# Mixer score levels computed in 32x32 and 64x64 blocks instead of full 128x128 tiles

### What does this kernel compute?

```python
log_f = logaddexp(log(lb), log1p(-lb) + log_sigmoid(fz))    # [head, 256, 128]
k = (1.0 - lb) * sigmoid(-fz)
q = silu(q_pre)
b = cumsum(log_f, axis=time)
# o[t] = sum over s <= t of  (q[t] * exp(b[t] - b[s])) . k[s]  *  v[s]
```

### What was edited?

The 8 levels keep their order and places. For the first six (0 to 16) each 128x128 tile of scores has four 32x32 blocks on the diagonal in which the level has entries. Only these are computed, each with 32 stationary columns of `GK` and 32 moving columns of `GQ`, and written to the 32 partitions of their keys, for all 4 heads and both halves into one PSUM bank of 256 columns. One masked copy takes them into a new tile `ATB`, with a mask of 32 columns. Level 32 has two such blocks per tile, level 64 has one of 64x64. They need no mask and are copied straight to `AT`. At level 32 `ATB` is also copied into the diagonal blocks of `AT`, by four copies of 32 partitions. `ATB` is cleared on GpSimd once per layer. A filler tile is allocated beside it.

Products per level: 8 before; 32 for each of the first six levels, then 16, then 8.

```diff
+LEVEL_BLOCKS = [[(0, 0), (32, 32), (64, 64), (96, 96)]] * 6 + [[(0, 32), (64, 96)], [(0, 64)]]
...
+        ATB = sb("ATB", [128, 2, HH, 32], c=outer)
+        sb("FILL2", [128, 576], c=outer)
...
+                b, n = P[4 + 2 * (i % 2)], min(max(LEVELS[i], 32), 64)
                 for a in range(2):
                     for h in range(HH):
-                        last = mm(P[4 + 2 * (i % 2) + a][:, h * 128:h * 128 + 128], GK[:, h, tok(a)], GQ[:, h, tok(a)], start=True, stop=True)
+                        for k0, q0 in LEVEL_BLOCKS[i]:
+                            last = mm(b[k0:k0 + n, (HH * a + h) * n:(HH * a + h) * n + n], GK[:, h, a * 128 + k0:a * 128 + k0 + n],
+                                      GQ[:, h, a * 128 + q0:a * 128 + q0 + n], start=True, stop=True)
...
-                for a in range(2):
-                    mk = CM[:, C_MASK + 128 * i:C_MASK + 128 * i + 128].bitcast(i32).unsqueeze(1).to_broadcast([128, HH, 128])
-                    V.copy_predicated(AT[:, a], mk, P[4 + 2 * (i % 2) + a][:].rearrange("p (h t) -> p h t", h=HH)).then_inc(dve.raised(), 1)
+                n, heads = min(max(m, 32), 64), AT[:].rearrange("p a h t -> p (a h) t")
+                got = P[4 + 2 * (i % 2)][:, 0:2 * HH * n].rearrange("p (h t) -> p h t", h=2 * HH)
+                if m < 32:
+                    mk = CM[:, C_MASK + 32 * i:C_MASK + 32 * i + 32].bitcast(i32).unsqueeze(1).to_broadcast([128, 2 * HH, 32])
+                    V.copy_predicated(ATB[:].rearrange("p a h t -> p (a h) t"), mk, got).then_inc(dve.raised(), 1)
+                else:
+                    for k0, q0 in LEVEL_BLOCKS[i]:
+                        V.tensor_copy(heads[k0:k0 + n, :, q0:q0 + n], got[k0:k0 + n]).then_inc(dve.raised(), 1)
+                if m == 32:
+                    for k0 in range(0, 128, 32):
+                        V.tensor_copy(heads[k0:k0 + 32, :, k0:k0 + 32], ATB[k0:k0 + 32].rearrange("p a h t -> p (a h) t")).then_inc(dve.raised(), 1)
...
+                Q.memset(ATB[:], 0.0).then_inc(pool.raised(), 1)
                 Q.memset(AT[:], 0.0).then_inc(pool.raised("cleared"), 1)
```

More of the change, by code:

```diff
@@ L43 @@
 C_COS, C_SIN, C_CAUSAL, C_ATTN = 0, 64, 128, 512
-C_MASK, C_COUNT, C_MIX = 0, 128 * 8, 128 * 8 + HH * HEAD
+C_MASK, C_COUNT, C_MIX = 0, 32 * 6, 32 * 6 + HH * HEAD
 SPLIT = 1.5 * 2.0 ** 8
@@ L2164, in constants @@
         mix[:, C_COUNT + g * HEAD:C_COUNT + g * HEAD + HEAD] = 1.0 / np.minimum(t[:HEAD] + 1, w)
[L2165 to L2168, removed]
+    s, q = p[:, None], p[None, :32]
+    for i, m in enumerate(LEVELS[:6]):
+        on = s % 32 == q if m == 0 else (q // m % 2 == 1) & (s % 32 // m == q // m - 1)
+        mix[:, C_MASK + 32 * i:C_MASK + 32 * i + 32] = on
     return {"c_early": early, "c_attn": attn, "c_mix": mix}
```

### What did one profiled run look like?

One profiled execution on the slowest core, in us unless ns is written; L12 is line 12 of the kernel. 1 busy time (PEld: TensorE's weight loads), 2 busy tenths in 40 slices (PEclk: granted clock), 3 DMA queues, 4 the chain that ended last, 5 costly groups with the idle time before them and its releaser, 6 DMA issues.

```text
span 1370.1 us, 22005 instructions
## 1 busy us (share of the span) xinstructions
PE 1346.6 (98%) x9502; PEld 1244.3 (91%) x9502; DVE 868.0 (63%) x1012; ACT 715.9 (52%) x954; POOL 56.4 (4%) x68
## 2 busy tenths in 40 slices
PE   7998999999999999999999999999999999999998
PEld 6998879889999989998999998999989999899997
DVE  6999676766445567767655547544566857655553
ACT  5998566664444453375544445444454345544443
POOL 1003000000000004000000000000000400000000
PEclk9999999999999999999999999999999999999999
DMA  9106556455656465355555565665556436655552
GB/s 278 53 32 209 180 173 199 140 186 179 201 197 194 167 217 165 120 186 189 195 185 185 192 208 172 201 200 196 201 173 212 152 107 211 198 186 185 185 185 92
DMA packets 180387, 242.63 MB, mean 177 GB/s; under 512 B 7546, under 2 KB 144004, under 8 KB 180292
## 3 DMA queue, kind: packets, MB, share of 16 engines
q1 hardware_dynamic: 178260, 234.92, 52.4%
q0 software_dynamic: 1744, 6.10, 1.6%
q10 hardware_dynamic: 288, 0.22, 0.1%
HBM read 240.17 MB, written 1.05 MB: 176 GB/s over the span
## 4 chain that ended last, share of the span: by engine, by line
PE 96%; ACT 1%; DVE 1%; DMA 1%; issue 0%; DVEq 0%; ACTq 0%; POOLq 0%
PE P L412 94%; PE P L447 1%; DMA G<-in_norm_g 1%; ACT BT L1132 1%; DVE WL L1435 0%; DVE RL L1447 0%; PE P L690 0%; DVE X L1457 0%; ACT YG L1160 0%; PE P L720 0%; ACT Y L1021 0%; DVE YS L1471 0%; ACT RH L1031 0%; ACT WH L1005 0%; PE P L831 0%
## 5 line engine op out<-in xcount | busy, mean ns | idle before, releaser
L1435 DVE TENSOR_TENSOR WL<-RAW,WH 128x2048 fp32r<-128x2048 f32 (+1 forms) x211 | 480.6, 2285 | 304.6 <-ACT WH L1005 303.7
L412 PE MATMUL P<-RH,WH 128*128 128x256 f32 x1856 | 515.9, 278 | 4.0 <-DVE RL L1447 2.7
L412 PE MATMUL P<-RL,WH 128*128 128x256 f32 x1856 | 513.1, 276 | 0.0
L412 PE MATMUL P<-RH,WL 128*128 128x256 f32 x1856 | 513.0, 276 | 0.0
L1005 ACT ACTIVATE WH<-RAW 128x2048 fp32r<-128x2048 f32 x214 | 406.6, 1903 | 189.6 <-DMA RAW<-in_ffn_w_up 78.6
L412 PEld LDWEIGHTS P<-RH,WH 128*128 128x128 f32 x1856 | 348.7, 188 | 5.9 <-DVE RL L1447 2.3
L412 PEld LDWEIGHTS P<-RL,WH 128*128 128x128 f32 x1856 | 348.7, 188 | 1.5
L412 PEld LDWEIGHTS P<-RH,WL 128*128 128x128 f32 x1856 | 348.4, 188 | 0.0
L412 PE MATMUL P<-WH,HLO 128*128 128x512 f32 x352 | 138.7, 394 | 0.0
L412 PE MATMUL P<-WL,HHI 128*128 128x512 f32 x352 | 138.0, 392 | 0.0
L412 PE MATMUL P<-WH,HHI 128*128 128x512 f32 x352 | 136.9, 389 | 0.0
(11 more groups left out here) (304 smaller groups left out, 1429.5 us busy)
## 6 DMA issues: line engine op xcount, KB each, us to landing
RAW<-in_ffn_w_gate SPq DMA_DIRECT2D x88, 512.0 KB, 4.2
RAW<-in_ffn_w_up SPq DMA_DIRECT2D x88, 512.0 KB, 5.3
RAW<-in_ffn_w_down SPq DMA_DIRECT2D x44, 1024.0 KB, 4.9
RAW<-in_w_in SPq DMA_DIRECT2D x36, 1024.0 KB, 5.1
RAW<-in_attn_w_in SPq DMA_DIRECT2D x16, 1024.0 KB, 5.4
RAW<-in_ssm_w_in SPq DMA_DIRECT2D x8, 1024.0 KB, 9.3
RAW<-in_w_out SPq DMA_DIRECT2D x8, 1024.0 KB, 5.1
RAW<-in_ssm_w_glu SPq DMA_DIRECT2D x4, 1024.0 KB, 6.6
```

What stands on the lines that cost most here:

```text
L412: return nc.tensor.matmul(*a, **k)
L1435: V.tensor_tensor(WL[:, s, 0:width], RAW[:, s, 0:width], WH[:, s, 0:width].bitcast(f32), SUB).then_inc(sem["lo_split"], 1)
```

### How long did it take before?

| | |
|---|---|
| median time | 1372.56 us |
| time of the profiled execution | 1370.1 us (its span) |
| TensorE matmul, busy | 1346.6 us, 98% of the span, 9502 instructions |
| VectorE, busy | 868.0 us, 63% |
| ScalarE, busy | 715.9 us, 52% |
| chain that ended last | TensorE 96% |
| matmuls of `GQ` and `GK`, all 136 products | 272 instructions, 33.2 us busy |
| TensorE's waits between 520 and 630 us, the first mixer | none but 0.2 us of "issue" at a weight load |
| granted clock of TensorE | full speed in all 40 slices |

### What happened to the run time?

The kernel now needs 0.96% less time.

The changed kernel takes 1359.2 us, the median of 4 runs (1358.36 to 1361.18 us), beside 1373.35 us for the kernel before on the same chip. The ratio is 0.9904, 95% interval 0.989 to 0.9918: faster by about 13 us by this ratio (the two medians lie 14.2 us apart). The forecast was 1370.5 us, between 1365 and 1374 us.

What follows compares the result with a forecast made beforehand. TensorE's own time per level was taken as the bound. Only level 64 was to get cheaper, 2 layers x 0.9 = 1.8 us less, giving 1370.8 us; predicted 1370.5 us, 8 times in 10 between 1365 and 1374 us.

Steps and rivals of the forecast that it cites:

- What bounds the kernel: In the mixer TensorE never waits for another engine, so only its own time counts; VectorE's shorter copies are worth nothing.
- What bounds a short matmul is its weight load: First six levels: 32 stationary columns load in about 0.0275 us, so 64 matmuls cost 1.76 us per level, as before.
- Fewer moving columns bring nothing: In the levels, cutting the moving columns saves no time: 64 moving took 0.116 us, no less than 128, with 128 stationary.
- older group: Matmuls elsewhere in the trace with 32 stationary columns, following each other at 0.22 / 8 = 0.0275 us, cited for the rate.
- way to the faster side: Loads for different output partitions may overlap: 0.018 us per matmul, 12 levels save 7 us, 1364 us; faster by over 0.3%: 0.26.
- Level 32: Level 32 as 32 matmuls with 64 stationary and 64 moving columns, 32 x 0.056 = 1.8 us, as before.
- Level 64: Level 64 as 16 matmuls with 64 stationary and 64 moving columns: halves to 0.9 us.
- The slower side: Fixed cost per matmul, say 0.035 us instead of 0.0275 us, adds 5.8 us: 1376.5 us; slower by over 0.3%: 0.12.

Runs made afterwards that it cites:

- the run whose levels took 5.88 us: Kernel before with each level product made as four of 32 stationary and 128 moving columns, 16 matmuls in a row into the same 32 partitions: 1449.32 us, one run.

### Why was the prediction wrong?

The forecast was 1370.5 us; measured were 1359.2 us. The main cause of the gain is that narrow matmuls which write different groups of 32 output partitions overlap on TensorE. In the changed kernel successive products go to four groups in turn, and a level of 64 matmuls of 32x32 takes 0.70 us where 16 full ones took 1.70 us. With exactly the same matmuls ordered so that 16 in a row write the same group, a level took 1.85 us and the kernel 1374.0 us, as long as the kernel before. The groups in turn are not enough by themselves either: with 32 stationary and all 128 moving columns, the groups in turn, a level took 1.88 us and the kernel 1379.6 us. So the gain comes from the overlap of matmuls that are also short, and not from the smaller number of columns alone.

**What bounds the kernel: right.** TensorE was said to be the only engine that counts around the levels, and VectorE's shorter copies worth nothing. With two further masked copies in each of the first six levels, 9.2 us of VectorE, the kernel still took 1360.9 us. One wait for VectorE did appear, about 0.2 us per layer at the third level.

**The step that failed: "What bounds a short matmul is its weight load", 0.0275 us for 32 stationary columns, and so 1.76 us for each of the first six levels, "as before".** The rate was taken from weight loads of 128 and 32 columns (192 and 109 ns). It comes near what these matmuls take in a row into the same partitions, 0.0289 us; whether the load is what bounds them there, no run shows. With four groups in turn 0.0109 us was measured, because matmuls of different groups overlap. A weight load stands ahead of each of them, so the loads run while matmuls of other groups are under way. The twelve levels saved 10.4 of the 13.2 us: 0.9 us each, and 0.7 us the two that wait for VectorE.

**"Fewer moving columns bring nothing": wrong.** Two proofs were offered. Matmuls of 128 stationary and 64 moving columns took 0.116 us, no less than with 128 moving; that reading holds for 128 stationary columns and says nothing of 32. The other was an older group (the stationary `CT` of the first layer) with 32 stationary and 128 moving columns, which follow each other at 0.0275 us. That this agreed with the rate of the loads was chance. With 32 stationary and 128 moving columns in the levels, a matmul took 0.0294 us with the groups in turn and 0.092 us in a row. The older group writes its four groups of 32 partitions in turn too, as the slice `r` of its products in the kernel shows. So it was seen with the overlap already in it, held up by its moving columns. With 32 moving columns the 0.092 us in a row fall to 0.0289 us. The prediction's way to the faster side was that the loads of different groups overlap and that 128 moving columns bound the older group, at 0.018 us and 1364 us. That was the right mechanism; it was still stronger, at 0.0109 us.

**Level 32 was misread.** It was costed at 1.8 us with blocks of 64x64; the change computes it in two blocks of 32x32 per tile. It took 0.62 us and saved 0.97 us per layer. Costed right, at the prediction's own rate of 32 x 0.0275 us, the forecast would have been about 1369 us, still out by 10.

**Level 64: right in kind, a little too cheap.** 0.9 us was forecast for 16 matmuls with 64 stationary columns. They all write the same 64 partitions, and they took 1.08 us, 0.0675 us each. The level saved 0.53 us per layer where 0.9 us was forecast.

**The slower side: not there.** A cost of 0.035 us per matmul instead of 0.0275 us was feared, as there are four times as many. The narrow ones followed each other at 0.0109 us. What a level does pay is at its edges: the first narrow matmul starts 0.20 us after the one ahead, where a full one started after 0.12 us.

The Trainium skill, in "TensorEngine Tiling (Array Packing)", section "Key Properties", states that "Different tiles can execute LdWeights and Matmul in parallel". The two orders of the same matmuls agree, 0.0109 against 0.0289 us. The same section of the Trainium skill says that a change of the tiling mode drains the engine; the 0.08 us at the edge are in line with it, though no run isolated them. The section "Instruction Overhead" of the same page of the Trainium skill gives each matmul about 60 cycles of overhead, which is an estimate of 0.025 us at 2.4 GHz. The trace differs where the groups are in turn, with 64 matmuls in 0.70 us at full granted clock, 0.0109 us each, and the measurement decides.

### What carries over to other kernels?

When an operand is cut into narrow stationary tiles, price a matmul by the group of output partitions that it writes: matmuls into one group followed each other at 0.0289 us here, those into four groups in turn at 0.0109 us. So let successive products go to different groups, and cut the moving columns too; either alone brought nothing here. Before a rate is taken from another place of a trace, look at which partitions the matmuls there write and in what order, because two bounds can give the same number.

### What did the runs show of the hardware?

- Time per f32 matmul instruction with 32 stationary columns, between starts: with 32 moving columns 0.0289 us in a row into one group of 32 partitions, 0.0109 us with four groups in turn. With 128 moving columns 0.092 and 0.0294 us. With two groups in turn it was 0.0194 us, and 0.032 us for the same 32 matmuls ordered 16 in a row. The overlap of four groups is thus 2.7 and 3.1 times, not four.
- A pass of 128 moving columns took 0.092 us with 32 stationary columns and 1.70 / 16 = 0.106 us with 128 stationary ones.
- VectorE's multiplication of `GQ` by the full `GF` at level 1, identical in both kernels, took 2.35 us per layer after the change and 1.27 us before. It feeds the level that TensorE now waits for.
- That multiplication ended 0.54 to 0.56 us behind the end of GpSimd's 1.89 us operation on `PU` in four kernels, however early it began. It began 0.08 us behind that operation's start in the changed kernel and 1.18 us in the kernel before. With 16 matmuls in a row into one group it was 1.23 us and took 1.21 us; with 128 moving columns and the groups in turn it was 1.30 us and took 1.13 us. In the run whose levels took 5.88 us it began 3.4 us after that operation had ended and took 0.69 us. This fits a VectorE that hardly gets on while that operation runs; no run moved the operation by itself.
